# Level masks and the first two heads' delta states, loaded before the input projection

**Profile.** The page is one execution under the profiler, slowest core; times in us unless marked ns, Lnnn a source line. Parts: engine busy times, 40 slices in busy tenths (PEclk is TensorE's granted clock), DMA queues, the critical chain, the costliest instruction groups (busy, mean ns, idle before and its releaser), DMA issues.

```text
span 2256.6 us, 30202 instructions
## 1 busy us (share of the span) xinstructions
PE 2093.8 (93%) x11648; PEld 1762.5 (78%) x11648; DVE 1581.7 (70%) x1588; ACT 1195.3 (53%) x1291; POOL 174.3 (8%) x209
## 2 busy tenths in 40 slices
PE   5999899888997999899886999999999999999993
PEld 2988677768996998687765888888888888888882
DVE  3678354745445777355646888898888989898882
ACT  2634333524434544333523777776777777777771
POOL 2020232000000021232000000000000000000000
PEclk9999999998998999999997999999999999999996
DMA  8555356334553545334342999999999999999980
GB/s 287 185 164 185 115 177 210 123 111 145 182 190 108 186 153 173 128 115 155 122 149 90 375 354 370 341 369 354 353 358 354 359 349 356 358 363 351 366 327 21
DMA packets 254542, 537.86 MB, mean 238 GB/s; under 512 B 9540, under 2 KB 56708, under 8 KB 252356
## 3 DMA queue, kind: packets, MB, share of 16 engines
q1 hardware_dynamic: 250596, 526.11, 66.3%
q0 software_dynamic: 3808, 9.80, 1.3%
HBM read 532.21 MB, written 3.67 MB: 237 GB/s over the span
## 4 chain that ended last, share of the span: by engine, by line
PE 46%; issue 6%; DVE 1%; ACT 0%; POOL 0%; DVEq 0%; ACTq 0%; POOLq 0%
PE ps L1099 27%; PE ps L1102 14%; PE ps L1554 1%; PE ps L1081 1%; PE ps L1566 1%; PE ps L1303 0%; PE ps L1311 0%; PE ps L1313 0%; PE ps L1117 0%; ACT wsp L445 0%; PE ps L1111 0%; PE ps L1126 0%; DVE tok L2152 0%; DVE hreg L1643 0%; DVE qreg L1658 0%
## 5 line engine op out<-in xcount | busy, mean ns | idle before, releaser
L450 DVE TENSOR_TENSOR wsp<-ring,wsp 128x2048 fp32r<-128x2048 f32 x341 | 776.9, 2289 | 175.2 <-ACT wsp L445 173.7
L445 ACT ACTIVATE wsp<-ring 128x2048 fp32r<-128x2048 f32 x341 | 650.4, 1916 | 264.6 <-PE ps L1102 263.3
L1099 PE MATMUL ps<-wsp,hT 128*128 128x512 f32 (+1 forms) x3328 | 749.2, 374 | 23.7 <-ACT wsp L445 10.5
L1099 PEld LDWEIGHTS ps<-wsp,hT 128*128 128x128 f32 x3328 | 583.7, 192 | 130.0 <-DVE hT L1635 9.3
L1102 PE MATMUL ps<-wsp,hT 128*128 128x512 f32 (+1 forms) x1664 | 388.7, 367 | 0.1
L1102 PEld LDWEIGHTS ps<-wsp,hT 128*128 128x128 f32 x1664 | 290.1, 189 | 52.5 <-DVE wsp L450 0.5
L1099 PE MATMUL ps<-wsp,fT 128*128 128x512 f32 x1072 | 264.3, 390 | 4.0 <-ACT wsp L445 2.6
L450 DVE TENSOR_TENSOR wsp<-qreg,wsp 128x2048 fp32r<-128x2048 f32 x112 | 252.2, 2288 | 12.6 <-ACT wsp L445 11.9
L1099 PEld LDWEIGHTS ps<-wsp,fT 128*128 128x128 f32 x1072 | 201.0, 188 | 45.8 <-issue 2.8
L445 ACT ACTIVATE wsp<-qreg 128x2048 fp32r<-128x2048 f32 x112 | 212.7, 1916 | 10.4 <-PE ps L1102 10.4
L1863 DVE TENSOR_TENSOR dnx<-ps,dnx 128x512 f32<-128x512 f32 x96 | 66.2, 690 | 109.4 <-PE ps L1313 108.8
(11 more groups left out here) (284 smaller groups left out, 1924.4 us busy)
## 6 DMA issues: line engine op xcount, KB each, us to landing
ring<-in_w_e_up SPq DMA_DIRECT2D x112, 1024.0 KB, 7.6
qreg<-in_w_e_gate SPq DMA_DIRECT2D x110, 1024.0 KB, 6.9
ring<-in_w_e_down SPq DMA_DIRECT2D x110, 1024.0 KB, 7.0
ring<-in_w_in SPq DMA_DIRECT2D x60, 1024.0 KB, 5.3
ring<-in_w_ada SPq DMA_DIRECT2D x48, 1024.0 KB, 5.3
ring<-in_w_ff_gate SPq DMA_DIRECT2D x11, 1024.0 KB, 5.4
ring<-in_w_ff_up SPq DMA_DIRECT2D x11, 1024.0 KB, 5.3
ring<-in_w_ff_down SPq DMA_DIRECT2D x11, 1024.0 KB, 5.5
```

Source lines behind the costliest of these rows:

```text
L445: act.activation(part(u, 0), unit(u), ACT.Copy).then_inc(unit_hi, 1)
L450: dve.tensor_tensor(part(u, 1), unit(u), part(u, 0).bitcast(F32), ALU.subtract).then_inc(unit_lo, 1)
L1099: mm(o, (hi, lo)[x], part(u, 0)[:, c:c + wide], start=(first and x == 0), stop=False)
```

**Timings so far.**

- median of 3 executions: 2254.31 us (2254.26 to 2256.04)
- profiled execution: 2258.51 us, span 2256.6 us
- busy over the span: TensorE 93%, VectorE 70%, ScalarE 53%, GpSimd 8%
- mean granted clock of TensorE: 0.966
- 234 to 256 us (layer 0, first pair's start): TensorE busy, granted clock: 12.97 of 22 us, 0.84
- 256 to 370 us (layer 0, level loop): TensorE busy, granted clock: 98 to 99%, 1.00
- masks, from issue to landing: 4.9 and 6.4 us
- states, from issue to landing: 6.5 to 7.9 us

**Reference program.**

```python
def gated_delta_chunked(q, k, v, g, beta, s0):
    ...
    decay = jnp.where(incl, jnp.exp(jnp.where(incl, diff, 0.0)), 0.0)
    kb = kc * bc[..., None]
    a_mat = jnp.where(strict, jnp.einsum('nbhik,nbhjk->nbhij', kb, kc) * decay, 0.0) + eye
    t_inv = lax.linalg.triangular_solve(a_mat, jnp.broadcast_to(eye, a_mat.shape),
                                        left_side=True, lower=True, unit_diagonal=True)
    u = jnp.einsum('nbhij,nbhjv->nbhiv', t_inv, vc * bc[..., None])
    w = jnp.einsum('nbhij,nbhjk->nbhik', t_inv, kb * jnp.exp(gc)[..., None])
    ...
    def step(S, xs):
        u_c, w_c, qk_c, qd_c, kd_c, gl_c = xs
        v_new = u_c - jnp.einsum('bhck,bhkv->bhcv', w_c, S)
        o_c = jnp.einsum('bhck,bhkv->bhcv', qd_c, S) + jnp.einsum('bhij,bhjv->bhiv', qk_c, v_new)
        S = S * jnp.exp(gl_c)[..., None, None] + jnp.einsum('bhck,bhcv->bhkv', kd_c, v_new)
        return S, o_c
    s_fin, o = lax.scan(step, s0, (u, w, qk, q_dec, k_dec, g_last))
```

**Patch.** GpSimd issues the masks' load, and a load of heads 0 and 1 of each direction's state, right after the two memsets that follow the norm's broadcast, ahead of the projection's units. These two heads' states get memory of their own (`s00`), for which `dnx` grows by 128 columns, and a semaphore of their own. The load behind the projection's last unit brings heads 2 to 7 alone (two of 384 KB). `state` reads `s00` for the first pair and `s0` for the others.

```diff
--- before.py
+++ after.py
@@ -169,7 +169,7 @@
         hT = turn_.enter_context(nc.sbuf_tensor("hT", [P, 2, KC, G * P], F32R))
         fT = turn_.enter_context(nc.sbuf_tensor("fT", [P, 2, 2, 4, P], F32R))
         turn_.close()
-        dnx = sb("dnx", [P, WRING * 2 * UNIT + 2 * 2048 + 2048])
+        dnx = sb("dnx", [P, WRING * 2 * UNIT + 2 * 2048 + 2048 + P])
 
         def cut(t, at, shape):
             n = 1
@@ -226,7 +226,8 @@
         junk = slot((G, P))
         s0 = cut(dnx, at[0], (DH, 2, P))
         lev = cut(dnx, at[0] + 2048, (LEV_W,))
-        assert at[0] + 2048 + LEV_W <= dnx.shape[1]
+        s00 = cut(dnx, at[0] + 2048 + LEV_W, (2, 2, P))
+        assert at[0] + 2048 + LEV_W + 4 * P <= dnx.shape[1]
 
         acc = [cut(hreg, 256 * s, (G, P)) for s in range(2)]
         l2s = [cut(hreg, 512 + 512 * s, (2, G, P)) for s in range(2)]
@@ -310,6 +311,7 @@
         s_gain = sem("gains_in")
         s_lev = sem("levels_in")
         s_st = sem("states_in")
+        s_st0 = sem("first_states_in")
         init_a = steps("init_act", 1, ["cond", "sel", "id"])
         init_p = steps("init_pe", 1, ["condT"])
         clr_v = steps("mod_cleared", 1, ["mod", "next"])
@@ -673,6 +675,9 @@
                 pool.wait_ge(nrm_p.sem, nrm_p.at("bc1", l, 0))
                 lg.inc(pool.memset(qkv[:, :, :, 0:PAD], 0.0), "pads")
                 lg.inc(pool.memset(qkv[:, :, :, PAD + P:TP], 0.0), "pads")
+                pool.dma_start(lev, A["levels"]).then_inc(s_lev, 16)
+                for d in range(2):
+                    pool.dma_start(s00[:, :, d, :], A["state%d" % l][0, d, 0:2].rearrange("h k v -> k h v")).then_inc(s_st0, 16)
                 if l == 0:
                     pool.wait_ge(clr_v.sem, clr_v.at("next"))
                     first_biases(1)
@@ -711,9 +716,8 @@
                 pool.wait_ge(l2_v.sem, l2_v.at("nm1", l, 3))
                 wait_used(pool, u_proj[l] + U_PROJ - 1)
 
-                pool.dma_start(lev, A["levels"]).then_inc(s_lev, 16)
                 for d in range(2):
-                    pool.dma_start(s0[:, :, d, :], A["state%d" % l][0, d].rearrange("h k v -> k h v")).then_inc(s_st, 16)
+                    pool.dma_start(s0[:, 2:DH, d, :], A["state%d" % l][0, d, 2:DH].rearrange("h k v -> k h v")).then_inc(s_st, 16)
 
                 pool.wait_ge(cnv_a.sem, cnv_a.at("s1", l, QKV_CH // 2 - 1))
                 for m in (2, 4, 5):
@@ -1275,10 +1279,11 @@
 
                 def state(i, s):
                     h = 2 * i + s
-                    pe.wait_ge(s_st, 32 * (l + 1))
+                    src = s0 if i else s00
+                    pe.wait_ge(s_st if i else s_st0, 32 * (l + 1))
                     pe.wait_ge(dh_a.sem, dh_a.at("tok%d" % s, l, i))
                     for x in range(2):
-                        ins = mm(ps[:, 6, 256 * x:256 * x + 256], ch(1 - x, h, 1), s0[:, h].rearrange("p d v -> p (d v)"),
+                        ins = mm(ps[:, 6, 256 * x:256 * x + 256], ch(1 - x, h, 1), src[:, h].rearrange("p d v -> p (d v)"),
                                  start=True, stop=True)
                     ohd.inc(ins, "kS%d" % s)
 
```

**Effect.** Run time stayed within half a per cent, down by 0.37%.

| | before | with the change |
|---|---|---|
| median | 2254.39 us (2253.1 to 2256.97) | 2247.07 us (2242.02 to 2249.45) |
| ratio | | 0.9963, 95% interval 0.9952 to 0.9974 |
| profiled execution, its span | 2258.51 us, 2256.6 us | 2245.46 us, 2243.7 us |
| TensorE busy | 2093.8 us | 2089.9 us |

The change makes the kernel faster by about 8 us of 2254 (5.9 to 10.8 by the interval). The two profiled executions stand 13 us apart, more than the medians: the one of before was slow for its kernel, the one behind the change fast for its own.

The account below looks back on a forecast made before the run. The prediction took TensorE's wait for the late-loaded state at each layer's delta-head start as the bound, then ScalarE's work and a nearly full TensorE. Sum: 2254.3 - 11.0 + 0.7 = 2244.0 us, range 2241.0 to 2248.5.

Parts of the forecast that it names:

- TensorE's 5.57 and 4.9 us of idle time: Start of the delta heads, layers 0 and 1: TensorE waits for the late-loaded state; loading it early removes the wait.
- 11.0 us forecast: Gain at both layers' starts: 5.8 us taken for layer 0 and 5.2 us for layer 1.
- ScalarE's copy of the second head's tokens: Layer 0 start: copy waiting for TensorE's transposes would be held by ScalarE's decays, ended at 242.69 us; gains 5.85 us.
- 5.85 forecast: Layer 0: how much earlier the second head's token copy, at 248.54 us before, would come; taken as 5.8 us.
- 5.2 us forecast: Layer 1 start: gain taken from a 4.9 us state wait and ScalarE's 5.3 us idle ahead of the copy.
- The charge of 0.7 us for the early loads: Layer 0, near 41 us: moved loads issued while ScalarE waits 1.07 us for a weight unit; nothing charged in layer 1.
- the prediction's rival: Another wait takes the freed time; loads delay both layers' projection by 3.2 us each: 2260.7 us; chance of slower 0.04.
- the starts' gain would reach the end whole: Behind the starts, the level loop keeps TensorE 98 to 99% busy, so both layers' gains, 11.0 us, reach the end.
- the sum forecast 10.3 us: Whole kernel: 11.0 us gained at the starts less 0.7 us charged for early loads, 2254.3 to 2244.0 us.

**Why the prediction was right, and where its sum was off.**

**The main cause is shown: the wait for the first heads' states is gone.** The prediction said that TensorE's 5.57 and 4.9 us of idle time ahead of the first head's state product (keys and queries times the loaded state) came from a load issued only behind the projection, and that an early load would remove it. In the changed kernel that product starts at 239.08 us instead of 244.11 in layer 0 and waits for no DMA in either layer. With the early loads made but the late ones still waited for, the kernel took 2255.75 us against 2254.76: no gain without the wait's removal. With the states early and the masks left late it took 2246.19 us, as much as the change (2247.07). With the masks alone early it took 2248.71 us, because the states then had nothing ahead of them in the queue and TensorE waited 1.92 us instead of 5.57 in layer 0. The change's gain hangs on the states' load; the masks' move adds nothing to it.

**The size at the starts came out, in part by luck: 11.0 us forecast, 11.2 and 10.9 us measured** in two pairs of traces, from the projection's last product to the first of the level loop (the six levels of the inversion). The prediction took it from ScalarE's copy of the second head's tokens, which would be held by ScalarE's own work instead of TensorE's transposes. In layer 0 both end together in the changed kernel, and the copy came 5.39 us earlier, against 5.85 forecast: TensorE's clock fell once more there and the decay sums that ScalarE waits for took 1.83 us instead of 1.05. In layer 1 the clock stayed at 1.00 and the start gained 5.82 us against 5.2 forecast. So one layer gave less and the other more, and the two misses cancel. The second pair has 5.10 and 5.75 us: there the changed kernel's clock stayed at 1.00 in both starts, and the kernel before waited 3.86 us in layer 0 instead of 5.57.

**Part of it is the clock, which the prediction did not price apart.** With TensorE kept busy through the wait by products that nobody reads, the kernel took 2251.92 us, 2.5 to 2.8 us less than before (0.5 to 4.5 by the interval), at a granted clock of 1.00 in both starts. Without them four state products take 2.07 us behind the wait, and 1.02 us with them. So about 3 of the 11 us, an estimate from that kernel, are half clock (1.2 instead of 2.4 GHz) behind the wait; the rest is the wait itself. The page "TensorE: Matmul & The Clock Gate" of the Trainium skill (section "The HAM clock gate") says that a gate lets through half or all of the pulses, by how busy the engine has been; the two levels of the same product and the busy run agree.

**The charge of 0.7 us for the early loads was not paid.** It was set for the weight unit that ScalarE waits for just as they are issued, ahead of layer 0's projection. ScalarE waited 1.04 us for it with the loads ahead, 1.07 us before, and the projection took 183.2 us in both layers in every trace. So the prediction's rival, that the loads would hold up the projection by 3.2 us a layer, falls too.

**The step that failed is that the starts' gain would reach the end whole.** The prediction reasoned that the level loop behind the starts keeps TensorE 98 to 99% busy (layer 0; in layer 1 it is 97%). The loop itself did pass the gain on: it takes 132.5 us in layer 0 and 128.8 in layer 1, within 0.2 us, in every trace. But some 11 us came at the starts, and the medians fell by 7.3 us (2254.39 to 2247.07) and, timed again, by 8.7 us (2255.35 to 2246.62), ratios 0.9963 and 0.9965; the sum forecast 10.3 us, which is inside both intervals (up to 10.8). Part of the missing 2 to 4 us is seen in the later stages: between the level loops and the experts' first product the changed kernel took 0.9 us more in one pair of traces and 2.7 us more in another, all of it in the latter as TensorE's busy time on the same products at a lower granted clock. Three traces with the states early have 2.5 us more there in the mean than three with the old wait, and in the routing ahead of the experts their clock was 0.51 to 0.56, where the five traces of kernels whose first products still needed the late load have 0.60 to 0.66. With the early loads made and the old wait kept, these stages were not longer (757.9 us against 761.4 and 758.8 before), so the early loads alone do not cost it. Why the clock is lower there when the starts are shorter stays open.

**What to carry to other kernels.**

A load that a stage needs first should be issued where its memory is free, not where the stage begins; a small buffer of its own for the first part (here 256 KB) suffices, if the rest lands while that part is worked on. Ask what stands ahead of it in the same queue: the masks' 832 KB, needed later, were in front of the states, and moving them alone brought 6 us. A gain read at one place of the trace need not reach the end whole where TensorE's clock falls in later stages (here 7 to 9 us of 11 did): price those stages' spread, or time both kernels several times, before counting on the last microseconds.

**What the runs showed of the chip.**

One wait costs twice: behind 3.9 to 6.0 us of idle time (three traces, both layers) TensorE ran its next products at half clock (2.07 us instead of 1.03 for four), and products without use in the wait bought back about 2.7 us of the kernel's time. In the changed kernel the masks' load landed only 6.4 to 7.9 us after its issue, between weight loads (two traces), against 4.8 to 6.4 us behind the projection before (two traces), and no trace shows that the projection paid for it.
